# Rectifier ahead of the right split, and another order of VectorE's lows, in the feed-forward rounds of a four-layer kernel

### What does this kernel compute?

```python
D_MODEL = 1024; SEQ = 256; D_FF = 4 * D_MODEL          # float32

# first_block, each of 2 layers
h = rmsnorm(x, norm_mlp[i])
x = x + jnp.square(jax.nn.relu(h @ w_ff1[i])) @ w_ff2[i]
gate = jax.nn.sigmoid(rmsnorm(x, norm_ple[i]) @ w_ple_gate[i])
x = x + gate * (p[i] @ w_ple[i])
...
# second_block, each of 2 layers
def sq_relu_mlp(x, w1, w2):
    return jnp.square(jax.nn.relu(x @ w1)) @ w2
x = layer_norm(ALPHA * x + sq_relu_mlp(x, mlp_w1[i], mlp_w2[i]), ln_ffn_g[i], ln_ffn_b[i])
```

### Which lines change?

From round 1 on (the second round), VectorE makes `t4` right behind `t2`, then the lows of the columns, the lows of the right forms and the lows of the first sum `t1`; before, the low of `t1` stood between `t2` and `t4`, and from round 2 on the right lows stood ahead of the column lows. From round 2 on ScalarE does the rectifier, square and split of the next unit ahead of the split of the right forms; before, behind it (round 1 had that order already). TensorE's waits count the lows in their new order.

```diff
@@ seven_rest(n, lo), on TensorE
                 if not first:
-                    pe.wait_ge(form_lo.sem, st.at(form_lo, DIGIT_FORMS * m + (3 if n > 1 else 2)))
+                    pe.wait_ge(form_lo.sem, st.at(form_lo, DIGIT_FORMS * m + 1))
                     for o, v in ((bank[4], 1), (bank[1], 0)):
...
                 pe.wait_ge(s_low.sem, st.at(s_low, m + 1))
-                pe.wait_ge(form_lo.sem, st.at(form_lo, DIGIT_FORMS * m + 3))
+                pe.wait_ge(form_lo.sem, st.at(form_lo, DIGIT_FORMS * m + (3 if first else 2)))
                 by_digits(bank[5], 2, right_hi[:, :, 1, :], w[:, :, 1, BANK:D], False, None)
                 by_digits(bank[7], 0, right_hi[:, :, 0, :], w[:, :, 0, BANK:D], final, form_used)
+                if not first:
+                    pe.wait_ge(form_lo.sem, st.at(form_lo, DIGIT_FORMS * m + 3))
                 by_digits(bank[3], 1, t_hi[0], t_lows[pre][0], final, form_used)
@@ act_mlp_seven, on ScalarE, rounds 2 to 6
             act_column_forms(st, act, tiles, pre, n)
-            act_right_forms(st, act, tiles, pre, n, lambda: hidden(2 * n + 2))
+            act_right_forms(st, act, tiles, pre, n, lambda: hidden(2 * n + 2), True)
@@ dve_forms(n), on VectorE
         dve.tensor_tensor(t2, b22, b12, ALU.subtract).then_inc(st.up(t_summed), 1)
-        lower(2, t_lows[pre][0], t1, t_hi[0])
+        if n == 0:
+            lower(2, t_lows[pre][0], t1, t_hi[0])
         form_free(st, dve, tiles, pre, n, 5)
         dve.wait_ge(t_summed.sem, st.at(t_summed, 4 * m + 3))
         dve.tensor_tensor(t4, b21, t2, ALU.subtract).then_inc(st.up(t_summed), 1)
-        if n > 1:
-            lower(3, low[:, :, :, BANK:D], w[:, :, :, BANK:D], right_hi)
         dve.wait_ge(t_summed.sem, st.at(t_summed, 4 * m + 4))
         lower(1, low[:, :, :, 0:BANK], w[:, :, :, 0:BANK], col_hi)
         after_columns()
-        if n <= 1:
-            lower(3, low[:, :, :, BANK:D], w[:, :, :, BANK:D], right_hi)
+        lower(3, low[:, :, :, BANK:D], w[:, :, :, BANK:D], right_hi)
+        if n:
+            lower(2, t_lows[pre][0], t1, t_hi[0])
         after_right()
```

### What did one profiled run look like?

How to read it: one execution, slowest core, us unless ns; L and a number is a source line. 1 busy time by engine, 2 the same in 40 slices (tenths; PEclk the granted TensorE clock), 3 DMA queues, 4 the chain that set the end, 5 groups by cost and what they waited for, 6 DMA issues and landing times.

```text
span 1435.3 us, 20431 instructions
## 1 busy us (share of the span) xinstructions
PE 1404.9 (98%) x8472; PEld 1198.2 (83%) x8472; DVE 1105.2 (77%) x1384; ACT 843.8 (59%) x1026; POOL 286.8 (20%) x109
## 2 busy tenths in 40 slices
PE   7999999999999999999999999999999999999997
PEld 5788889999877788889899788588888888888996
DVE  5335668999952454759999769878999957589998
ACT  4465647767445563647677356657767326277773
POOL 4599150000028695310000000000000005000000
PEclk9999999999999999999999999999999999999999
DMA  8833436656546642447656443405655453166651
GB/s 308 304 118 105 162 118 235 235 175 207 177 144 235 219 143 84 160 175 244 200 179 211 158 167 106 139 31 204 235 189 193 153 204 118 41 215 235 212 167 71
DMA packets 159243, 250.30 MB, mean 174 GB/s; under 512 B 16192, under 2 KB 77360, under 8 KB 159024
## 3 DMA queue, kind: packets, MB, share of 16 engines
q1 hardware_dynamic: 158888, 248.91, 50.4%
q10 hardware_dynamic: 264, 0.10, 0.0%
HBM read 247.94 MB, written 1.05 MB: 173 GB/s over the span
## 4 chain that ended last, share of the span: by engine, by line
PE 77%; DVE 17%; ACT 3%; issue 2%; POOL 1%; DMA 0%; DVEq 0%; ACTq 0%
PE psum L528 73%; PE psum L535 4%; DVE w_lo L1292 3%; DVE w_lo L1435 2%; DVE w_lo L1285 1%; DVE ring L1442 1%; DVE big L1439 1%; DVE s_lo L1471 1%; DVE x L1506 1%; DVE t_lo L1435 1%; POOL w_lo L1285 1%; DVE x L3011 1%; DVE big L3005 1%; ACT w_hi_big L1342 1%; DVE hT L1449 0%
## 5 line engine op out<-in xcount | busy, mean ns | idle before, releaser
L528 PE MATMUL psum<-ht_hi,w_lo 128*128 128x256 f32 x960 | 269.6, 281 | 3.6 <-ACT work L1362 2.6
L528 PE MATMUL psum<-w_lo,ht_hi 128*128 128x512 f32 (+1 forms) x576 | 222.5, 390 | 0.9 <-DVE w_lo L1285 0.9
L528 PEld LDWEIGHTS psum<-ht_hi,w_lo 128*128 128x128 f32 x960 | 180.0, 187 | 8.5 <-issue 6.3
L528 PEld LDWEIGHTS psum<-w_lo,ht_hi 128*128 128x128 f32 x576 | 108.6, 189 | 22.5 <-DVE w_lo L1285 1.7
L528 PE MATMUL psum<-ht_lo,w_hi_tmp 128*128 128x256 f32 x448 | 125.1, 279 | 0.0
L528 PE MATMUL psum<-ht_hi,w_hi_tmp 128*128 128x256 f32 x448 | 125.1, 279 | 0.0
L528 PE MATMUL psum<-ht_lo,w_hi_rows 128*128 128x256 f32 x448 | 125.0, 279 | 0.0
L528 PE MATMUL psum<-ht_hi,w_hi_rows 128*128 128x256 f32 x448 | 124.7, 278 | 0.0
L1285 POOL TENSOR_TENSOR w_lo<-ring,w_hi_work 128x2048 fp32r<-128x2048 f32 x12 | 57.4, 4785 | 247.2 <-ACT w_hi_work L1265 247.2
L528 PE MATMUL psum<-hT,ring 128*128 128x256 f32 (+2 forms) x480 | 89.8, 346 | 0.0
L528 PEld LDWEIGHTS psum<-hT,ring 128*128 128x128 f32 (+1 forms) x480 | 78.2, 186 | 10.5 <-issue 2.4
(11 more groups left out here) (451 smaller groups left out, 4003.7 us busy)
## 6 DMA issues: line engine op xcount, KB each, us to landing
ring<-in_w_ff SPq DMA_DIRECT2D x20, 2048.0 KB, 8.0
ring<-in_mlp_w SPq DMA_DIRECT2D x20, 2048.0 KB, 8.5
ring<-in_w_in SPq DMA_DIRECT2D x19, 2048.0 KB, 8.2
ring<-in_w_ff SPq DMA_DIRECT2D x48, 512.0 KB, 4.6
ring<-in_mlp_w SPq DMA_DIRECT2D x48, 512.0 KB, 4.6
ring<-in_w_out SPq DMA_DIRECT2D x4, 2048.0 KB, 7.7
ring<-in_w_ple_gate SPq DMA_DIRECT2D x4, 2048.0 KB, 7.8
ring<-in_sb_ssm_w_in SPq DMA_DIRECT2D x4, 2048.0 KB, 8.0
```

The costliest lines, as they stand in the source:

```text
L528: ins = pe.matmul(o, lhsT, rhs, start=start, stop=stop)
```

### How fast was the old version?

| | |
|---|---|
| time, median of 3 runs (lowest to highest) | 1437.68 us (1437.35 to 1437.87) |
| the profiled execution's own time, its span | 1437.46 us, 1435.3 us |
| busy share of TensorE (PE), VectorE (DVE), ScalarE (ACT), GpSimd (POOL) | 98%, 77%, 59%, 20% |
| chain that ended last: PE, DVE, ACT, issue | 77%, 17%, 3%, 2% |
| mean granted clock of TensorE | 0.997 |

### Did it help?

New time over old: 1.0032, so close to no change.

The kernel after takes 1441.91 us (median of nine runs, 1440.80 to 1443.59) against 1437.68 us before (nine runs, 1436.74 to 1438.11): a ratio of 1.0032, with a 95% interval of 1.0023 to 1.0040, or 4.2 us slower. Its profiled execution has a span of 1439.5 us beside 1435.3 us.

The account below looks back on a forecast made before the run. TensorE and VectorE were taken as both nearly full, so the gain was at most 4.4 us of waits. Gains of 2.6 us in the last two layers and losses of 2.6 in the first two gave 1437.5 us, range 1434.3 to 1441.0.

Parts of the forecast that it names:

- TensorE's waits would go (4.4 us): On TensorE, four waits for the rectifier (2.6 us in all) and two for a form's low (0.9 us each) all go.
- each round would cost VectorE about 0.3 us more: On VectorE, two waits now open cost an estimated 0.3 us in each of some six rounds, about 1.9 us by the end.
- VectorE would leave each part 1.0 to 1.4 us later: At each feed-forward part's end, VectorE is 1.0 to 1.4 us later, after 0.93 us disappears in idle time.
- the first two layers would lose 1.3 us each: TensorE already waits there for VectorE's additions (0.9 us in two waits), so each is charged 1.3 us instead of gaining 0.65.
- TensorE's products end the last two parts: In the last two layers TensorE's products end the part, so about 1.3 us of each 1.55 us gain is kept.
- The way to slower that the prediction named: Right split behind the rectifier idles VectorE every round; four parts end about 1.5 us later: 1443.7 us; slower had chance 0.16.

### Why was the prediction wrong?

The main cause: the new order takes away what stood between dependent operations on VectorE. The third sum starts 1.33 us after the second instead of 1.14 us after a low that it does not need, the column lows 1.26 us after the third sum. That makes a round of VectorE 20.88 us where it was 20.55, and VectorE comes to the additions to `x` 0.79 to 1.36 us later in each of the four feed-forward parts. So the 4.4 us of waits that TensorE was rid of gained nothing: counted from the first sum to the work behind the part, the first two parts became 1.37 and 1.04 us longer, the last two stayed as they were (0.23 us shorter, 0.17 us longer). With only the low of the first sum put back between the two sums, and all else of the change kept, the kernel took 1435.86 us: the loss was gone.

- **That TensorE's waits would go (4.4 us)** was right: neither the four waits for the rectifier nor the two for the right lows are in the trace after.
- **That each round would cost VectorE about 0.3 us more** was right in mechanism and size: 0.33 us measured, from 1.14 to 1.33 and 1.26 us between starts. With two such waits opened in the old order, and nothing moved, the kernel took 1439.37 us, 1.7 us more than before.
- **That VectorE would leave each part 1.0 to 1.4 us later, since 0.93 us of idle time ahead of its last low would take up a part**, was right in three parts (1.36, 1.03 and 1.14 us) and a little high in the third (0.79). The idle time is gone in the trace after.
- **That the first two layers would lose 1.3 us each** was right: their parts grew by 1.37 and 1.04 us, and TensorE waited 2.43 us for the additions in each, where it had waited 0.43.
- **That TensorE's products end the last two parts, so that about 1.3 us of each gain is kept**, is the step that failed. VectorE had only 0.89 us of waiting for TensorE in the tail of such a part, and its lateness of 0.79 and 1.14 us used that up. TensorE came early to the last step of `ff2` and waited there, 0.49 and 0.87 us, for VectorE's last low. So each of the two parts ends by VectorE's additions and layer norm, and next to nothing is kept: -0.23 and +0.17 us, where the forecast had 2.6 us of gain. With the low of the first sum put back, where VectorE was no later at these additions than before, the two parts did become 0.99 and 0.97 us shorter.
- **The way to slower that the prediction named, VectorE idle behind the later right split in every round**, is not the cause. With the right split ahead of the rectifier again and VectorE's new order kept, the kernel still took 1440.68 us, and with the split behind the rectifier, but the low of the first sum put back, it took 1435.86. In the trace after the split holds VectorE only in the first two layers: rounds of 20.98 and 21.13 us instead of 20.88 in the first, and 0.24 and 0.22 us in the last round of the first and the second, together some 0.8 us.

The failed step makes about 2.5 of the 4.4 us between the forecast 1437.5 and the measured 1441.91 us. For the rest, the 1.8 us outside the parts, the prediction has no term, and its cause is known in part. In the profiled execution after, the granted clock of TensorE fell to its lower level (1.2 of 2.4 GHz) for 3.4 us in two places while it had work, in that before in one, near 20 us. The first follows on TensorE's wait of 2.43 us in the tail of the first layer; the same wait in the second layer was followed by no fall. The second (near 923 us) follows on a wait of 2.67 us that the kernel before has too, without a fall there; in the kernel with the low of the first sum put back, the fastest of all, the clock fell there as well. Busy times by stretch (the column behind POOL is the clock):

```profile
390.00:395.00 5.00, 5.00 (x20) 4.10 (x21) 4.86 (x7) 0.00 (x0) 0.00 (x0) 0.66 0.00 0
803.90:808.90 5.00, 4.21 (x23) 3.59 (x24) 4.93 (x7) 0.00 (x0) 0.00 (x0) 1.00 0.00 0
922.50:927.50 5.00, 5.00 (x17) 3.26 (x17) 2.98 (x6) 0.67 (x1) 0.00 (x0) 0.66 0.65 246
```

Matmul by matmul against the trace before, TensorE lost 1.45 us at the first of these falls, and 1.57 us at the second, of which 0.86 us was made up at once; where only the kernel before had a fall it kept a gain of 1.03 us. So the falls make about 1.1 us of the difference of these two profiles. Another 0.5 us lies ahead of the fourth part, where ScalarE waited 0.61 us for a weight's transfer; no run ties that to the change.

The clocks of the other executions say the same. The mean granted clock was 0.994 to 0.997 in the nine of the kernel after, and 0.996 to 0.999 in 31 of the kernel before. Where it was 0.997, the kernel after took 1440.80 and 1441.06 us, and the kernel before 1437.85 us in the mean of 13, some 3.1 us less. So about 1 of the 4.2 us goes with the lower clock. Whether the longer waits bring that clock about was not settled.

One more thing stays open. The two waits of the change cost 0.33 us in a round and two waits opened in the old order 0.26; no run tells why an opened wait ahead of the third sum costs 0.19 us in one and 0.12 in the other.

### What carries over to other kernels?

Where two engines are both nearly full, removing a wait of one gains only what the other lets through: before counting a gain, look at which engine starts the last operations of the stage, and how much it waits there. An independent operation between two dependent ones on the same engine hides the wait between them; when reordering such a queue, list every pair of neighbours that becomes dependent, and multiply its price by the rounds. Keep the fillers, and move what the other engine waits for around them: that gave 1435.86 us here, where the whole reordering gave 1441.91.

### What did the runs show of the hardware?

On VectorE an operation of 128x1024 elements started 1.14 us after one of the same size that it did not wait for, 1.25 to 1.26 us after one whose completion it waited for by a semaphore, and 1.32 to 1.33 us after it in the two places where a wait for the buffer stood ahead of that wait. The Trainium skill, "VectorE: DVE Perf Modes", section "The DRAIN you can't avoid", says of eight copies with a semaphore behind each that the semaphore costs nothing extra. For a wait between these subtractions the runs differ: two waits on the operation just before, with nothing else changed, took VectorE's round from 20.55 to 20.81 us, and the measurement decides.
